# One-row product for c, constants in one transfer, another order on VectorE, first transfers on SyncE's queue: a hybrid attention and SSD layer on eight cores

## The chip, the cores and the metric

The kernel runs on one Trainium2 chip, on all eight of its NeuronCores, with the same program on each and other data. The metric is the time of one launch in microseconds, which is that of the slowest core. A kernel is run several times and the median is given; beside it stands one execution that the hardware profiler recorded, and its trace is what is read here.

## The reference, cut to what matters

One decoder layer over 1024 tokens of width 1024, all in fp32. A vector c shifts and scales the input; one projection feeds a latent attention of 8 heads (MLA) and a state-space branch of 16 heads (Mamba-2 SSD, chunks of 128 tokens); both are gated, joined, projected back and added to the input under a layer norm.

```python
mod = c @ w_ada + b_ada                       # shift, scale, gate: 3 x 1024
u = x * (1.0 + scale) + shift
q_lat, kv_lat, z_attn, xbc, dt_raw, z_ssm = split(u @ w_in)   # 384, 320, 1024, 1536, 16, 1024
# attention: q = rms(q_lat) @ w_qb, k and v = rms(c_kv) @ w_kvb, rope on 64 columns, causal softmax
o_attn = mla_branch(...) * silu(z_attn)
# SSD: causal convolution of 4 taps, dt = softplus(dt_raw + dt_bias), da = -dt * exp(a_log)
xbc = silu(causal_depthwise_conv(xbc, conv_w, conv_b)); xs, bm, cm = split(xbc)
y_diag = einsum((cm @ bm) * exp(segment sums of da), xs * dt)  # inside the last chunk
y_off = einsum(cm, states of the chunks before, exp(cumulated da))
o_ssm = rms((y_diag + y_off + xs * d_skip) * silu(z_ssm)) * ssm_norm_g
mixed = concat(o_attn, o_ssm) @ w_out
return layer_norm(2 ** 0.25 * x + gate * mixed)
```

## The kernel before, in words

**Tiling.** Each core computes the 128 output rows of one chunk. It gets the tokens up to and including its own chunk, padded in front to 1024 columns (`real` marks those that are not padding), as eight chunks with its own the last (OWN), and repeats for all of them what its rows depend on: keys, values, convolution and states.

**Products.** TensorE multiplies fp32 numbers as three products of rounded halves, high x high, low x high and high x low (`three`, L506 to L508). So each operand is split: ScalarE copies a weight block from `raw` to `wh` (the "split", `high`, L938), GpSimd subtracts and writes `wl` (`low`, L466; VectorE in the first stage). Blocks of 128 x 512 weights stream through three `raw` slots and five split slots. SyncE issues a block's transfer when the block before it in its slot is split; ScalarE splits block b when TensorE has used block b - 5. The last blocks, those of w_out, have four extra slots as well (`more`).

**Order of the work.** It is written out by hand for each engine, and semaphores hold them together. In order:

- *Start.* GpSimd fills constants. SyncE's queue brings c as 128 x 8 columns (`ccol`); VectorE makes eight diagonal 128 x 128 tiles of it (`diag`), and two products with a matrix of ones (L519) write c into all 128 rows of PSUM, from where ScalarE copies it (`crow`). Around them TensorE runs warm-up products (`warm`, L514). Meanwhile ScalarE's queue brings the constants by column (`colv`), the first weight block and the first input tile, the tile in two halves.
- *First stage*, k = 0 to 7: VectorE's `modulation` (L1302) turns the k-th rows of w_ada and `crow` into shift and scale, ScalarE (`uh`, L953 and L957) and VectorE make u and its low half, and TensorE multiplies it with the first four tiles of xbc (L535 to L547). With k = 2 ScalarE issues three more transfers: `rows` (dt_bias, a_log, d_skip and the rope frequencies, one row sent to all partitions), `real`, and `posi` (positions).
- *Keys and values' latents* (`kvs`), then the middle part: a list of blocks for TensorE, MID: C (two tiles of xbc for one chunk), Z (gates and query latent), X[j, a] (tile j of xbc, half a), Q (the query's second product). Between blocks TensorE has small jobs, by the table `gaps`: `turn_x(j)` (L659) transposes tile j after its convolution; `states(j)` (L674) multiplies the weighted tokens into the chunk's state; `segments`, `turn_rope_keys`, `turn_query_latent` (L647), `turn_keys` share one bank of PSUM and come one after the other.
- The other engines follow this list. For tile j ScalarE makes the last tap of the convolution (`last_tap`, L997), VectorE the other three (`conv`, L1394), ScalarE `silu` (L1002), numbered so that silu(i) is that of tile i - 2; after turn_x(j) VectorE multiplies by the token weights (`weighted(j)`, xw, L1488) and ScalarE copies the own chunk (`own_x(j)`, xs, L1071) and the state (`keep_state(j)`, L1075). ScalarE's jobs stand before or after the split that belongs to a block, by the calls `before(m, job)` and `after(m, job)`. A change of function on ScalarE can need a table load (L1126).
- `segment_exp` (L1079) takes the exponential of 16 segment matrices `gd`, with a table load ahead of it and one behind; `segment_weights` (L1509) multiplies them; `ssm_inside(g)` (L758) uses them. The keys are turned by the rope in `k_tmp` and `kr` (L1469, L1474), the query in `q_tmp` (L1576). `keys_high` and `keys_low` (kth, ktl, L1521), `query_latent_high` and `query_latent_low` (qth, qtl, L1097, L1527) split what TensorE transposed. `y_skip` is xs times d_skip.
- *Absorbed query, scores, softmax, values, head outputs*, in four pairs of heads, with the products of w_out between them; then the gate and the layer norm.

## Time and profile before

| | us |
|---|---|
| median of 3 runs | 350.13 (348.73 to 350.17) |
| the profiled execution | 348.68 |
| its span on the slowest core, 5 | 346.9 |
| its spans on the eight cores | 339.8 to 346.9 |

| engine, core 5 | busy us | share of the span |
|---|---|---|
| TensorE, products (PE) | 323.4 | 93% |
| TensorE, weight loads (PEld) | 277.9 | 80% |
| VectorE (DVE) | 219.8 | 63% |
| ScalarE (ACT) | 160.3 | 46% |
| GpSimd (POOL) | 139.2 | 40% |
| transfers | 51.32 MB | mean 148 GB/s |

The span is the time from the first to the last instruction of a core; the time of the execution is a little longer. Busy shares are means over all stages. A wait is an engine's idle time, put down to what ended it; in a wait's row stand the total, how often, and the longest, in us. The granted clock (PEclk) is that of TensorE: 1.00 is 2.4 GHz, 0.50 is 1.2 GHz. Each core fetches its own copy of all weights.

### The profile page before, as it was taken

What the parts mean: (1) busy time and instruction counts of PE and PEld (TensorE: products, weight loads), DVE (VectorE), ACT (ScalarE), POOL (GpSimd) and SP (SyncE); (2) the same over time, 40 slices, a digit from 0 to 9 for tenths busy, and PEclk for the clock granted to TensorE, in tenths of its full rate; (3) what the DMA queues carried; (4) which work ended last, traced back from release to release, by engine and by line L of the source; (5) the groups of instructions that cost most, each with busy time, mean ns of one, the idle gap of its engine ahead of it and who ended that gap; (6) DMA issues with size and microseconds to landing.
All of it is one profiled execution on the core that took longest, in us unless ns stands there. A gap on an engine that the chain in (4) does not pass through costs nothing.

```text
span 346.9 us, 4792 instructions; the slowest of 8 cores (339.8 to 346.9 us)
## 1 busy us (share of the span) xinstructions
PE 323.4 (93%) x1790; PEld 277.9 (80%) x1790; DVE 219.8 (63%) x361; ACT 160.3 (46%) x275; POOL 139.2 (40%) x118
## 2 busy tenths in 40 slices
PE   7999899999999799999999989969999999999980
PEld 4888678999988587888888878859788979898850
DVE  2796898999679971295524044596695435363846
ACT  2332337850653517443435675643464352656440
POOL 1000000620347873597876837502410250737522
PEclk9999999999999989999999999998999999999997
DMA  7998996111124632344454324627378184647501
GB/s 181 320 325 232 334 329 236 54 27 43 40 81 124 152 91 61 95 148 123 124 142 131 111 70 151 208 77 179 115 208 248 52 223 150 179 125 190 175 0 60
DMA packets 22230, 51.32 MB, mean 148 GB/s; under 512 B 3008, under 2 KB 4160, under 8 KB 21952
## 3 DMA queue, kind: packets, MB, share of 16 engines
q1 hardware_dynamic: 19904, 44.90, 43.9%
q10 hardware_dynamic: 2304, 6.12, 5.7%
q8 instruction: 14, 0.23, 0.3%
q14 instruction: 8, 0.07, 0.1%
HBM read 50.49 MB, written 0.52 MB: 147 GB/s over the span
## 4 chain that ended last, share of the span: by engine, by line
PE 48%; DVE 21%; DMA 17%; ACT 6%; issue 3%; POOL 2%; SPq 2%; POOLq 0%; DVEq 0%; ACTq 0%
PE banks L506 12%; PE banks L507 12%; PE banks L508 12%; DMA kv_raw<-w_kv 5%; DMA wada<-w_ada_rows 5%; DVE cx L1394 4%; DMA xin<-xt 4%; PE banks L674 3%; DVE cxk L1394 2%; DVE gd L1509 2%; PE banks L659 2%; PE banks L839 2%; POOL wl L466 1%; DMA raw<-w_out 1%; PE banks L758 1%
## 5 line engine op out<-in xcount | busy, mean ns | idle before, releaser
L466 POOL TENSOR_TENSOR wl<-raw,wh 128x512 fp32r<-128x512 f32 (+1 forms) x81 | 107.4, 1342 | 173.3 <-ACT wh L938 173.3
L938 ACT ACTIVATE wh<-raw 128x512 fp32r<-128x512 f32 (+1 forms) x91 | 55.0, 618 | 87.2 <-PE banks L508 31.6
L506 PE MATMUL banks<-uh,wh 128*128 128x512 f32 (+1 forms) x112 | 42.9, 383 | 0.6 <-POOL wl L466 0.6
L508 PE MATMUL banks<-uh,wl 128*128 128x512 f32 (+1 forms) x112 | 42.0, 375 | 0.0
L507 PE MATMUL banks<-ul,wh 128*128 128x512 f32 (+1 forms) x112 | 42.0, 375 | 0.0
L1394 DVE SCALAR_TENSOR_TENSOR cx<-banks,colv_sb,cx 128x1023 f32<-128x1023 f32 (+2 forms) x21 | 26.9, 1282 | 0.7
L1302 DVE CUSTOM_DVE_ANT_0 wada<-wada,crow,colv_sb 128x1024 f32<-128x1024 f32 x16 | 19.9, 1282 | 9.5 <-ACT crow L947 5.2
L546 PE MATMUL banks<-ul,wh 128*128 128x512 f32 x64 | 25.0, 390 | 0.4 <-DVE ul L1347 0.4
L547 PE MATMUL banks<-uh,wl 128*128 128x512 f32 x64 | 24.9, 389 | 0.0
L506 PEld LDWEIGHTS banks<-uh,wh 128*128 128x128 f32 x112 | 21.1, 188 | 4.3 <-POOL wl L466 0.9
L508 PEld LDWEIGHTS banks<-uh,wl 128*128 128x128 f32 x112 | 21.1, 188 | 3.9
L507 PEld LDWEIGHTS banks<-ul,wh 128*128 128x128 f32 x112 | 21.1, 189 | 3.4
L466 POOL TENSOR_TENSOR wl<-more,wh 128x512 fp32r<-128x512 f32 x11 | 14.8, 1356 | 22.1 <-ACT wh L938 22.0
L506 PE MATMUL banks<-wkvh,uh 128*128 128x336 f32 x64 | 20.4, 319 | 0.0
L508 PE MATMUL banks<-wkvh,ul 128*128 128x336 f32 x64 | 20.3, 317 | 0.0
L507 PE MATMUL banks<-wkvl,uh 128*128 128x336 f32 x64 | 20.2, 316 | 0.0
L506 PE MATMUL banks<-pth,ckh 128*128 128x256 f32 x64 | 18.3, 286 | 0.0
L508 PE MATMUL banks<-pth,ckl 128*128 128x256 f32 x64 | 18.1, 283 | 0.0
L507 PE MATMUL banks<-ptl,ckh 128*128 128x256 f32 x64 | 18.1, 283 | 0.0
L1632 DVE TENSOR_TENSOR ptl<-banks,pth 128x512 fp32r<-128x512 f32 x16 | 10.3, 685 | 11.8 <-ACT pth L1220 11.8
L674 PEld LDWEIGHTS banks<-xw,btok 128*128 128x128 f32 x112 | 13.5, 192 | 3.6 <-DVE xw L1488 1.9
L540 PE MATMUL banks<-uh,wh 128*128 128x512 f32 x56 | 14.1, 394 | 2.2 <-ACT uh L957 2.2
(259 smaller groups left out, 764.4 us busy)
## 6 DMA issues: line engine op xcount, KB each, us to landing
raw<-w_z SPq DMA_DIRECT2D x32, 256.0 KB, 2.7
wada<-w_ada_rows SPq DMA_DIRECT2D x7, 1024.0 KB, 15.0
raw<-w_out SPq DMA_DIRECT2D x18, 256.0 KB, 5.0
raw<-w_xbc SPq DMA_DIRECT2D x16, 256.0 KB, 2.7
wgate<-w_gate ACTq DMA_DIRECT2D x8, 512.0 KB, 6.8
xin<-xt SPq DMA_DIRECT2D x7, 512.0 KB, 15.2
more<-w_out SPq DMA_DIRECT2D x14, 256.0 KB, 5.7
raw<-w_qb SPq DMA_DIRECT2D x9, 256.0 KB, 2.8
```

The lines of the kernel that those rows point to most:

```text
L466: pool.tensor_tensor(lo, raw_of(b), hi.bitcast(F32), ALU.subtract).then_inc(w_split, 1)
L506: pe.matmul(dst, ah, bh, start=start, stop=False)
L507: pe.matmul(dst, ah, bl, start=False, stop=False)
L508: return pe.matmul(dst, al, bh, start=False, stop=stop)
L540: pe.matmul(bk(2 * t + n), h[:, t * P:(t + 1) * P], uh[:, k, n * HB:(n + 1) * HB], start=False, stop=False)
L546: pe.matmul(bk(2 * t + n), h[:, t * P:(t + 1) * P], ul[:, k, c], start=False, stop=False)
L547: mm = pe.matmul(bk(2 * t + n), l[:, t * P:(t + 1) * P], uh[:, k, c], start=False, stop=k == KT - 1)
L674: mm = pe.matmul(bk(7)[:, (j % 4) * P:(j % 4 + 1) * P], btok[:, c, g * P:(g + 1) * P], xw[:, j % 2, c, :], start=c == 0, stop=c == PRIOR - 1)
L938: act.activation(split_to(b)[0], raw_of(b), ACT.Copy).then_inc(w_hi, 1)
L1302: ins = dve.tensor_tensor_reduce(a, a, crow[:], 1.0, colv[:, col + k:col + k + 1], ALU.mult, ALU.add, accum_out=modc[:, 8 * part + k:8 * p ...
L1394: ins = dve.scalar_tensor_tensor(o, src[:, k:k + S] if i == 0 else src[:, 0:S - back], tap(k), o, ALU.mult, ALU.add)
L1632: dve.tensor_tensor(ptl[:, 4 * q:4 * q + 4, c], bk(4 + q).rearrange("p (t l) -> p t l", t=4), pth[:, 4 * q:4 * q + 4, c].bitcast(F32), ALU ...
```

## The change

- *Start.* c comes as one row of 1024 into the buffer of the diagonal tiles, and the two products have one row of ones and one row of c as operands; VectorE's diagonals go. TensorE's warm-up waits for the matrix of ones alone, which GpSimd now fills first, and for the five constants only later; nine warm products stand ahead of the products for c and eight behind, where six and fourteen stood. The transfer of `ccol` goes behind the first stage's. The first input tile, now whole, and the first weight block go from ScalarE's queue to SyncE's.
- *Constants.* `rows`, `real` and `posi` become columns of `colv`, which grows from 81 to 177 columns; the three transfers at k = 2 go.
- *VectorE.* The keys' rope, now `turned_keys`, moves from behind the norm of kvs to behind segments(1); `segment_weights` from between keys_low(1) and keys_low(2) to ahead of query_latent_low; weighted(7) ahead of absorbed_low(0); absorbed_low(1) forward and y_skip back.
- *ScalarE.* keep_state(0) moves ahead of the split at X[3,0]; last_tap(9) ahead of keys_high(2); segment_exp and its two table loads from the block before X[6,1] to X[5,1]; silu(9) ahead of turned_query(1).
- *TensorE.* turn_x(7) moves ahead of ssm_inside(0). The values' product writes its two halves to two banks and signals each; ScalarE copies and the head products start by half.
- *Slots.* The late blocks of w_out use the four extra slots first and then the raw slots, not the other way round.

```diff
-WARM = (6, 14, 6, 3)
+WARM = (9, 8, 6, 3)
...
+        rows, real = colv[:, NCOL:NCOL + NROW], colv[:, NCOL + NROW:NCOL + NROW + CH]
+        posi = colv[:, NCOL + NROW + CH:NCOL + NROW + 2 * CH].bitcast(I32)
...
-                q = (MORE0 + turn) % NRAW if turn < NRAW else turn
+                q = NRAW + turn if turn < NMORE else (MORE0 + turn - NMORE) % NRAW
...
-            sp.dma_start(ccol[:], c_in_d).then_inc(c_in, 16)
+            sp.dma_start(c_row, c_row_d).then_inc(c_row_in, 16)
             for k in range(KT):
                 ada_weights(k)
                 first_inputs(k)
+            sp.dma_start(ccol[:], c_in_d).then_inc(c_in, 16)
...
+            pool.memset(ones[:], 1.0).then_inc(ones_ready, 1)
             ch.link(pool.memset(ident[:], 0.0))
...
-            pe.wait_ge(consts, 5)
+            pe.wait_ge(ones_ready, 1)
...
             warm(WARM[0])
-            pe.wait_ge(c_diag, 1)
+            pe.wait_ge(c_row_in, 16)
             for n in range(2):
-                pe.matmul(bk(6 + n), ones[:], diag[:, n * HB:(n + 1) * HB], start=True, stop=True).then_inc(c_spread, 1)
+                pe.matmul(bk(6 + n), ones[0:1, :], c_row[:, n * HB:(n + 1) * HB], start=True, stop=True).then_inc(c_spread, 1)
             warm(WARM[1])
+            pe.wait_ge(consts, 5)
...
+            turn_x(7)
             ssm_inside(0)
             absorb(1)
-            turn_x(7)
...
-                mm.then_inc(pv_ready, 1)
+                    mm.then_inc(pv_ready, 1)
...
-            act.dma_start(raw_of(0), weight_source(0)).then_inc(w_in[0], 16)
-            act.dma_start(xin[:, 0, 0:HB], xt_in[0, :, 0:HB]).then_inc(x_first, 16)
-            act.dma_start(xin[:, 0, HB:S], xt_in[0, :, HB:S]).then_inc(x_in[0], 16)
...
-                if k == 2:
-                    act.dma_start(rows[:], rows_in[0].partition_broadcast(P)).then_inc(const_in, 16)
-                    act.dma_start(real[:], real_in).then_inc(const_in, 16)
-                    act.dma_start(posi[:], pos_in_d).then_inc(const_in, 16)
...
-            after(AT_X[3, 0], keep_state, 0)
+            before(AT_X[3, 0], keep_state, 0)
...
+            after(AT_X[7, 1], last_tap, 9)
             after(AT_X[7, 1], keys_high, 2)
-            after(AT_X[7, 1], last_tap, 9)
-            after(AT_X[6, 1] - 1, table, "natural_log_exp_and_others")
-            after(AT_X[6, 1] - 1, segment_exp)
-            after(AT_X[6, 1] - 1, table, "silu_and_others")
+            after(AT_X[5, 1], table, "natural_log_exp_and_others")
+            after(AT_X[5, 1], segment_exp)
+            after(AT_X[5, 1], table, "silu_and_others")
...
             segments(1)
+            turned_keys()
             weighted(2)
...
             rope_keys_low(1)
+            segment_weights()
             query_latent_low()
...
             keys_low(1)
-            segment_weights()
             keys_low(2)
```

**VectorE behind the norm of kvs.** The place is the start of the middle part, where kvs are normed (L1463 before, L1451 after), the token weights made (wdec), tiles 0 and 1 weighted (xw), the C-B products masked (bct), tile 2 convolved (cx) and the first segments taken (gd). Before:

```order
L1463 TENSOR_TENSOR kvs<-kvs,rr 128x8x256
L1469 TENSOR_TENSOR k_tmp<-kvs,cs 128x256 x4
L1474 TENSOR_TENSOR kr<-k_tmp 128x8x32 x4
L1479 TENSOR_TENSOR wdec<-wdec,dt 128x112
L1488 TENSOR_TENSOR xw<-banks,wdec 128x512
L1488 TENSOR_TENSOR xw<-banks,wdec 128x384
L1495 TENSOR_TENSOR bct<-banks,tri_u 128x256
```

And now:

```order
L1451 TENSOR_TENSOR kvs<-kvs,rr 128x8x256
L1468 TENSOR_TENSOR wdec<-wdec,dt 128x112
L1477 TENSOR_TENSOR xw<-banks,wdec 128x512
L1477 TENSOR_TENSOR xw<-banks,wdec 128x384
L1484 TENSOR_TENSOR bct<-banks,tri_u 128x256
...
L1492 TENSOR_SCALAR gd<-banks,a_own 128x128 x8
L1458 TENSOR_TENSOR k_tmp<-kvs,cs 128x256 x4
L1463 TENSOR_TENSOR kr<-k_tmp 128x8x32 x4
```

The eight instructions of the keys' rope went from ahead of the token weights to behind the first eight segments, past the weighting of tiles 0 and 1 and the convolution of tile 2.

**ScalarE from X[5,1] to the block before X[6,1].** The rows begin with the splits that end with the one at X[5,1] (wh), the copy of tile 4's own chunk (xs) and the last tap of tile 5 (cx). Before:

```order
L938 ACTIVATE wh<-raw 128x512 x4
L1071 ACTIVATE xs<-banks 128x128
L997 ACTIVATE cx<-banks,colv_sb 128x1024
L938 ACTIVATE wh<-raw 128x512 x3
L1109 ACTIVATE za<-banks 128x512
...
L938 ACTIVATE wh<-raw 128x512 x3
L1126 ACT_TABLE_LOAD
L1079 ACTIVATE gd<-gd 128x2048
L1126 ACT_TABLE_LOAD
L1097 ACTIVATE qth<-banks,colv_sb 128x128 x3
```

And now:

```order
L941 ACTIVATE wh<-raw 128x512 x4
L1067 ACTIVATE xs<-banks 128x128
L993 ACTIVATE cx<-banks,colv_sb 128x1024
L1122 ACT_TABLE_LOAD
L1075 ACTIVATE gd<-gd 128x2048
L1122 ACT_TABLE_LOAD
L941 ACTIVATE wh<-raw 128x512 x3
L1105 ACTIVATE za<-banks 128x512
```

The exponential of the segments and the two table loads stood ahead of the copies of the query's latent (qth), and stand now behind the tap of the convolution (cx), ahead of three splits.

## Rows read from the trace of the kernel before

**Rows 1.** Spans and mean granted clocks of three cores.

```profile
core 4: 345.4 us, clock 0.986
core 5: 346.9 us, clock 0.985
core 6: 339.8 us, clock 0.990
```

**Rows 2.** Waits of TensorE on core 5: engine, line, what ended them, total, times, longest.

```profile
PE banks L758 <- DVE ktl L1521: 2.7, 1, 2.7
...
PE banks L659 <- ACT xs L1071: 2.3, 1, 2.3
PE banks L540 <- ACT uh L957: 2.2, 2, 1.7
PE banks L674 <- DVE xw L1488: 1.3, 1, 1.3
PE banks L674 <- ACT state L1075: 0.8, 1, 0.8
```

**Rows 3.** Waits of TensorE on core 4.

```profile
PE banks L540 <- ACT uh L957: 2.8, 1, 2.8
...
PE banks L506 <- ACT xs L1071: 2.0, 1, 2.0
```

**Rows 4.** Windows, core 5: us, busy PE PEld DVE ACT POOL, PEclk, DMA share, GB/s.

```profile
28.00:32.00 4.00, 4.00 (x19) 3.30 (x19) 3.24 (x5) 1.25 (x1) 0.00 (x0) 1.00 0.68 134
121.20:124.50 3.30, 3.30 (x13) 2.85 (x11) 2.52 (x4) 0.60 (x2) 2.42 (x2) 0.50 0.31 78
233.90:237.20 3.30, 3.30 (x17) 3.30 (x17) 2.16 (x6) 0.00 (x0) 0.00 (x0) 0.50 1.00 328
```

**Rows 5.** The same window of core 6.

```profile
28.00:32.00 4.00, 4.00 (x20) 3.30 (x19) 3.40 (x5) 1.57 (x2) 0.00 (x0) 1.00 0.95 303
```

**Rows 6.** Timeline of TensorE, core 5, start: start, duration, what, count, [idle before, releaser].

```profile
2.42 2.93 PE L514 MATMUL banks<-tri_u,ones 128*128 128x128 f32 x12 [2.42 <-POOL bns L461]
5.14 3.58 PE L519 MATMUL banks<-uf,ones 128*128 128x512 f32 x4
```

**Rows 7.** Timeline of VectorE, core 5, behind the norm of kvs.

```profile
110.71 4.70 DVE L1469 TENSOR_TENSOR k_tmp<-kvs,cs 128x256 f32<-128x256 f32 x4
115.45 2.54 DVE L1474 TENSOR_TENSOR kr<-k_tmp 128x256 f32<-128x256 f32 x4
...
119.30 1.16 DVE L1488 TENSOR_TENSOR xw<-banks,wdec 128x512 f32<-128x512 f32 x2
```

**Rows 8.** Timeline of ScalarE, core 5.

```profile
118.54 0.62 ACT L938 ACTIVATE wh<-raw 128x512 fp32r<-128x512 f32 x1
...
125.59 0.26 ACT L1071 ACTIVATE xs<-banks 128x128 f32<-128x128 f32 x1
...
181.86 0.63 ACT L938 ACTIVATE wh<-raw 128x512 fp32r<-128x512 f32 x1 [3.58 <-PE banks L508]
...
189.85 0.63 ACT L938 ACTIVATE wh<-raw 128x512 fp32r<-128x512 f32 x1 [2.33 <-DMA raw<-w_xbc]
...
197.28 1.28 ACT L1126 ACT_TABLE_LOAD   x1
198.57 1.92 ACT L1079 ACTIVATE gd<-gd 128x2048 f32<-128x2048 f32 x1
...
281.19 0.63 ACT L938 ACTIVATE wh<-raw 128x512 fp32r<-128x512 f32 x1 [2.65 <-DMA raw<-w_out]
```

**Rows 9.** Timeline of VectorE, core 5, around the last keys.

```profile
220.98 6.35 DVE L1509 SCALAR_TENSOR_TENSOR gd<-gd,dt,bct 128x128 f32<-128x128 f32 x16
...
232.61 1.42 DVE L1576 TENSOR_TENSOR q_tmp<-qf,cs 128x256 f32<-128x256 f32 x4
```

**Rows 10.** Timeline of TensorE, core 5, ahead of X[6,1].

```profile
193.82 0.49 PE L647 MATMUL banks<-ident,qlat 128*128 128x128 f32 x3
```

**Rows 11.** Wait of VectorE on core 5 at the low halves of the query's latent.

```profile
DVE qtl L1527 <- ACT qth L1097: 11.0, 1, 11.0
```

More of the change, by code:

```diff
@@ L111, in build_program @@
     c_in_d = dram("c_cols", [P, KT])
-    colv_in = dram("colv", [P, NCOL])
-    rows_in = dram("rows", [1, NROW])
+    c_row_d = dram("c_row", [1, D])
+    colv_in = dram("colv", [P, NCOL + NROW + 2 * CH])
     long_in = dram("long_rows", [4, D])
@@ L143, in build_program @@
         limit = nc.sbuf_usable_end
-        (ident, ones, tri_u, tri_s, colv, rows, ccol, real, posi, posf, modc, cs, dtv, dte, dt, aa, wdec,
+        (ident, ones, tri_u, tri_s, colv, ccol, posf, modc, cs, dtv, dte, dt, aa, wdec,
          a_own, exp_a, ss, rr, mx, nmx, sm, rinv, yss, bns, xrc), e = at(base, [
             ("ident", [P, P], F32), ("ones", [P, P], F32), ("tri_u", [P, P], F32), ("tri_s", [P, P], F32),
-            ("colv_sb", [P, NCOL], F32), ("rows_sb", [P, NROW], F32), ("ccol", [P, KT], F32), ("real", [P, CH], F32),
-            ("posi", [P, CH], I32), ("posf", [P, CH], F32), ("modc", [P, 16], F32),
+            ("colv_sb", [P, NCOL + NROW + 2 * CH], F32), ("ccol", [P, KT], F32), ("posf", [P, CH], F32), ("modc", [P, 16], F32),
             ("cs", [P, CH, 2, HALF], F32), ("dtv", [P, CH, SSM_H], F32), ("dte", [P, CH, SSM_H], F32),
@@ L393, in first_inputs @@
             def first_inputs(k):
[L394 to L396 removed]
+                if k > 0:
+                    weights(k)
                 if k >= 3:
@@ L1187, in _ @@
             keys_high(3)
+            silu(9)
             turned_query(1)
             absorbed_high(0)
-            silu(9)
             absorbed_high(1)
@@ L1463, in _, with turned_keys @@
             dve.tensor_tensor(v, v, rr[:].unsqueeze(2).to_broadcast([P, CH, KVLAT]), ALU.mult).then_inc(ck_ready, 1)
-            dve.wait_ge(cs_ready, 1)
-            lo, hi = kvs[:, :, KVLAT:KVLAT + HALF], kvs[:, :, KVLAT + HALF:KVLAT + ROPE]
-            cos, sin = cs[:, :, 0, :], cs[:, :, 1, :]
-            for i, (a, b) in enumerate(((lo, cos), (hi, sin), (hi, cos), (lo, sin))):
-                m = ch.mark(dve.tensor_tensor(k_tmp[:, i], a, b, ALU.mult))
-            ch.need(m)
-            for copy in range(2):
-                for half, op in ((0, ALU.subtract), (1, ALU.add)):
-                    o = copy * ROPE + half * HALF
-                    ins = dve.tensor_tensor(kr[:, :, o:o + HALF], k_tmp[:, 2 * half], k_tmp[:, 2 * half + 1], op)
-            ins.then_inc(kr_ready, 1)
+            def turned_keys():
+                dve.wait_ge(cs_ready, 1)
+                lo, hi = kvs[:, :, KVLAT:KVLAT + HALF], kvs[:, :, KVLAT + HALF:KVLAT + ROPE]
+                cos, sin = cs[:, :, 0, :], cs[:, :, 1, :]
+                for i, (a, b) in enumerate(((lo, cos), (hi, sin), (hi, cos), (lo, sin))):
+                    m = ch.mark(dve.tensor_tensor(k_tmp[:, i], a, b, ALU.mult))
+                ch.need(m)
+                for copy in range(2):
+                    for half, op in ((0, ALU.subtract), (1, ALU.add)):
+                        o = copy * ROPE + half * HALF
+                        ins = dve.tensor_tensor(kr[:, :, o:o + HALF], k_tmp[:, 2 * half], k_tmp[:, 2 * half + 1], op)
+                ins.then_inc(kr_ready, 1)
             def weights_of_tokens():
@@ L1582, in _ @@
             ins.then_inc(q_rope, 1)
+            weighted(7)
             absorbed_low(0)
-            weighted(7)
-            dve.wait_ge(xs_copied, CH)
-            by_head = lambda v: v.rearrange("p (h d) -> p h d", d=64)
-            dve.tensor_tensor(by_head(y[:]), by_head(xs[:]), rows[:, R_DSKIP:R_DSKIP + SSM_H].unsqueeze(2).to_broadcast([P, SSM_H, 64]),
-                              ALU.mult).then_inc(y_skip, 1)
+            absorbed_low(1)
             for q in range(2):
@@ L1606, in row_max @@
                 dve.tensor_scalar(nmx[:, h:h + 1], mx[:, h:h + 1], -1.0, None, ALU.mult).then_inc(s_max, 1)
-            absorbed_low(1)
+            dve.wait_ge(xs_copied, CH)
+            by_head = lambda v: v.rearrange("p (h d) -> p h d", d=64)
+            dve.tensor_tensor(by_head(y[:]), by_head(xs[:]), rows[:, R_DSKIP:R_DSKIP + SSM_H].unsqueeze(2).to_broadcast([P, SSM_H, 64]),
+                              ALU.mult).then_inc(y_skip, 1)
             dve.wait_ge(y_skip, 1)
```

62 lines of the change are left out of this document (26 added, 36 removed).

## The prediction

> **What bounds the kernel now.** I began with the spans of the cores: the launch lasts as long as its slowest core, core 5, which needs 346.9 us where core 6 needs 339.8 and core 4 needs 345.4 [rows 1]. All eight run the same instructions, so those 7 us are waits and clock, not work. Next the waits of TensorE on core 5: beyond its warm-up it stood still for 2.7 us before ssm_inside(0), 2.3 before turn_x(1), 2.2 in the first stage, 1.3 and 0.8 before two of the state products [rows 2]. On core 4 the same places read differently: 2.8 in the first stage, and 2.0 for own_x(1) a few products behind turn_x(1) [rows 3]. Between these places TensorE is the bound, so a term counts only if it shortens a wait of TensorE, its clock, or the ends of the span. The windows of core 5 give two more things [rows 4]: in 28:32 the transfers reach 134 GB/s, against 328 in 233.9:237.2, and the granted clock is 0.50 (1.2 GHz) in 121.2:124.5 and 233.9:237.2, each right behind one of the long waits. 3.3 us at half clock cost half their work, 1.7 us. Core 6 has 303 GB/s in 28:32 [rows 5].
>
> **The change, part by part.** The profiled execution took 348.68 us with a span of 346.9, so 1.8 us lie around it; it stands 0.4% under the median of the three runs, 350.13. The sum is made against 348.68, on core 5 first.
>
> *Start.* TensorE no longer waits for GpSimd's five constants (2.42) but for the ones alone, the first of GpSimd's fills, which I put at 1.1, an estimate within those 2.42. Its first 12 passes, six warm products, take 2.7 us, 0.45 each [rows 6]; nine of them from 1.1 end at 5.2, and the product that spreads c began at 5.14 before. So removing VectorE's eight diagonal products, which lay beside the warm-up, brings nothing. The one-row product streams the same 512 columns as before, so its 3.58 us stay. Only if the clock rises sooner, because warm-up began sooner, does it shrink, by 1.8 at most. With x(0) and w(0) on SyncE's queue in front of the second wada, x(0) arrives whole and w(0) a little later. Bounds 0 and -1.8; I take -0.3, since the later inputs set the end of this stage anyway.
>
> *First stage.* The three transfers for rows, real and posi go; colv grows from 324 to 708 bytes a partition but stays at the very start. Core 5 lost (328-134) x 4 us = 0.78 MB in 28:32 [rows 4], 2.4 us at 328 GB/s, just while the rows transfer ran, and the next input made TensorE wait 2.2 [rows 2]. I take -2.2. Core 6 sent the same rows and lost little [rows 5], so the low end is 0.
>
> *turned_keys moved behind segments(1).* Its 4.70 us of k_tmp and 2.54 of kr stood from 110.71 to 117.99, and weighted(0) behind them ended at 119.30 + 1.16 = 120.46 [rows 7], with own_x(0)'s copy behind it and TensorE's 2.3 us of waiting for that [rows 2]. Without them weighted(0) is done 7.3 us sooner, by about 114. But own_x(0) still stands in ScalarE's order behind the split that ends at 119.16 [rows 8]: with its own 0.26, 119.4 in place of 120.7. So TensorE still waits about 1.0 of the 2.3. Then X[3,0] needs own_x(1), which came at 125.59 [rows 8] out of the chain of splits and weight loads, which the change leaves alone; core 4 waits 2.0 for it [rows 3]. So 2.3 + 1.7 (clock) become 1.0 + 2.0: -1.0. Bounds -4.0 and 0. At its new place it runs beside GpSimd, too. Its cover there is some 5 us, until ScalarE's own_x(2). The products for the query, four of the same shape, took 1.42 in all with GpSimd idle [rows 9], against 4.70 for k_tmp while GpSimd split weights. With kr the new place costs 3 (twice 1.42) to 7 us (4.70 + 2.54); I take 5, at no cost to TensorE, and at 7 about 2 us.
> The Trainium skill (GPSIMD Engine Reference, its table of SBUF interfaces) says that GpSimd shares SBUF interfaces with VectorE, and that VectorE instructions with two SBUF inputs contend. That speaks against a place beside GpSimd's splits; the two rows agree with it, and by it the 7 us hold and this term is -1.0 + 2.
>
> *keep_state(0) ahead of the split.* The 0.8 before states(1) goes [rows 2]. But turn_x(2) needs silu(4), and that stands behind a split of 0.63, the copy of the latent keys and a table load of 1.28 [rows 8], all of which the copy of the state now delays by its own quarter microsecond; I estimate that TensorE arrives half a microsecond early there. -0.3, bounds -0.8 and 0.
>
> *segment_exp and its two table loads* go from the block before X[6,1] to right behind X[5,1]. Where they were, query_latent_high waited for them, weighted(5) behind it, and TensorE 1.3 [rows 2]: gone. At the new place X[5,1] ends at 181.86, where ScalarE splits X[6,0], and the tap of the convolution follows, to 183.8; now come 1.28 + 1.92 + 1.28 = 4.5 us [rows 8]. Everything behind them on ScalarE is queued: the splits of three Z blocks, through them GpSimd's low halves, through them the weight transfer for X[6,1] that ScalarE already waited for until 189.85 [rows 8], the rope copy behind that, and silu(7). TensorE needs the last two at 193.82 [rows 10]; the split of 189.85 and the rope copy behind it, another 0.6, end at about 191, so there are some 2.5 us of slack. 4.5 less 2.5: +2.0, bounds 0 and +4.6. With the 1.3 that goes, net +0.7.
>
> *segment_weights forward.* Its 6.35 us stood between two ktl [rows 9] and pushed conv(9) and the last ktl, for which TensorE waited 2.7 and then ran at half clock, 1.7. At the new place, ahead of qtl, VectorE waited 11.0 us for ScalarE [rows 11], which covers it. turn_x(7) and silu(9) forward fill the rest. -4.3, bounds -4.4 and -2.
>
> *Slots for w_out, head outputs, the skip product.* At 281.19 ScalarE waited 2.65 for a w_out block before it could copy probabilities [rows 8]; that block now has one of the extra slots and is fetched early. The head products start on the first of two halves. Each gives a few tenths: -1.0 together, bounds 0 and -1.5. absorbed_low, weighted(7) and y_skip change places among work that TensorE does not wait for: 0.
>
> The sum on core 5: -0.3 - 2.2 - 1.0 - 0.3 + 0.7 - 4.3 - 1.0 = -8.4, so 340.3. But core 4 did not have the 2.7 and the half clock behind it. From 345.4 it loses 0.3 + 2.8 in the first stage [rows 3], nothing at X[3,0], 0.3, gains 0.7, and loses about 1.3 at the rest: -4.0, so 341.4 of span and 343.2 with the 1.8. The slowest core then lies between; **I forecast 342 us.**
>
> **The rivals.**
> *Slower: ScalarE blocked at X[5,1].* The 4.5 us delay a loop of three raw slots (split, low half, transfer, split). If transfers there are slow, the delay returns for each of the three, and TensorE falls to half clock behind it. To lose the gain of 8.4 + 0.7 it must cost 9.1, over 10.9 for slower by 0.5%: three rounds of a 3.6 us wait. With 11 to 13 the time is 351 to 353. Against it: the slack of 2.5 us in each round, and that the same 4.5 us one X block later cost 1.3.
> *The rows transfer was not the cause of the dip.* For: core 6 sent it too and has 303 GB/s there [rows 5]. Then 2.2 to 2.8 stay on the slow cores: 344.5.
> *Little or no cost at X[5,1], and no half clock anywhere.* 342 - 2 - 1.7 = 338.3. For: on core 6 the mean clock is 0.990, on core 5 it is 0.985 [rows 1].
> *All comes back.* ScalarE's order (own_x, silu, splits) may release TensorE no earlier than now, as with core 4's 2.0: only segment_weights and a part of the start remain, 346 to 349.
> *The change does not do what it says at the start:* c needs as long with one row as with the diagonal. That is my forecast already, and within 0.3.
>
> **How the numbers follow.** Forecast (340.5 to 343.5): 0.42. Dip stays (343.5 to 346): 0.23. No new cost: 0.20. All comes back: 0.09. Slower: 0.06. The range 338 to 347 holds the first three and a part of the fourth. About 0.5%, 1.75 us, is what a measurement can tell from no change: faster means under 348.4. Faster 0.42 + 0.23 + 0.20 + 0.03 = 0.88, same 0.07, slower 0.05.
>
> **What would show it.** Start: the spreading product begins near 5.2 again. First stage: no window under 250 GB/s in 24:36, and no wait of TensorE over 1 us for uh. turn_x(1): a wait of about 1.0 for own_x(0), then about 2 before X[3,0]. keep_state: no wait for the state before states(1). segment_exp: no wait for weighted(5) before states(5), and in its place about 2 us near turn_query_latent and turn_x(5). segment_weights: no wait over 0.5 before ssm_inside(0), clock 1.00 there. I am wrong if waits of over 4 us appear behind X[5,1], if the first stage does not end 2 us sooner on the slow cores, or if TensorE waits for weighted(2).

## The result: 344.3 us, 1.4% faster, and the profile after

The changed kernel took 0.986 of the time of the kernel before (95% interval 0.981 to 0.991); the profiled execution took 344.26 us where that of before took 348.68. Measured once more, in five rounds, the ratio was 0.985 (0.981 to 0.989), the median 345.57 us. Runs in which the cores of one die showed a lower clock and took some per cent longer (two of the first four here, one of e2) are left out. The forecast was 342 us, the range 338 to 347.

Spans of the cores of the changed kernel:

```profile
core 4: 339.1 us, clock 0.993
core 5: 341.6 us, clock 0.971
core 6: 339.8 us, clock 0.980
core 7: 342.5 us, clock 0.975
```

Core 5 lost 5.3 us [rows 1], core 4 lost 6.3, core 6 nothing. Yet the clock of core 5 is lower than before, 0.971 against 0.985. The waits of TensorE on core 5 (engine, line, what ended them; total, times, longest) show what went and what came:

```profile
PE banks L516 <- ACT wh L941: 2.8, 1, 2.8
PE banks L662 <- ACT cx L998: 2.4, 3, 1.1
PE banks L508 <- ACT xs L1067: 2.2, 1, 2.2
PE banks L516 <- POOL ones L452: 1.1, 1, 1.1
PE banks L650 <- DVE k L1504: 0.9, 1, 0.9
PE banks L662 <- ACT xs L1067: 0.8, 1, 0.8
```

Of [rows 2] the 2.7 for ktl, the 2.2 for uh and the 1.3 for xw are gone, and the 2.3 ahead of turn_x(1) (L662 now) has shrunk to 0.8. New are 2.8 in the warm-up for the first split, 2.2 ahead of X[3,0] for own_x(1), 0.9 for k ahead of turn_query_latent, and 2.4 in three places for silu. The windows of core 5 (us, busy time of PE, PEld, DVE, ACT, POOL, then granted clock, DMA share, GB/s):

```profile
8.00:12.00 4.00, 1.59 (x8) 1.29 (x7) 2.50 (x4) 0.41 (x1) 0.00 (x0) 0.50 0.98 319
12.00:16.00 4.00, 3.64 (x17) 3.67 (x18) 3.62 (x4) 1.63 (x3) 0.00 (x0) 0.50 1.00 327
...
28.00:32.00 4.00, 4.00 (x19) 3.30 (x18) 3.96 (x7) 1.66 (x2) 0.00 (x0) 1.00 1.01 325
195.30:198.60 3.30, 3.30 (x12) 2.81 (x11) 3.30 (x3) 1.37 (x3) 3.30 (x3) 0.50 0.34 93
```

The dip of [rows 4] in 28:32 is filled, 325 GB/s in place of 134. The half clock has moved: from 121 and 234 us to the start and to 195.3:198.6, right behind the 0.9 for k and a wait of 1.1 for silu(7).

One core says little here, since waits and clock differ from core to core and the slowest sets the time. So the trace's landmarks on TensorE, taken from all eight cores, make the table by which every run below is read (medians over the cores, and the largest where it says max). *start* is when the first product of the key and value latents starts, the end of the first stage; A is from turn_x(0) to turn_x(1), B to turn_x(2), C from turn_x(4) to turn_x(5), D to turn_x(6), E from there to the first scores, F from there to TensorE's last product; us.

```
kernel        start  (max)      A      B      C      D      E  (max)      F
before        61.02  63.63  21.46  16.66  18.88  20.20  26.28  31.67  93.19
after         60.10  61.32  20.20  16.91  20.93  20.24  26.07  26.79  91.41
e1            59.73  60.28  20.36  16.99  20.99  19.60  26.07  26.65  91.41
e2            60.39  60.66  20.83  17.04  21.10  20.22  26.07  26.09  91.39
e3            59.97  61.33  21.74  16.70  18.88  20.27  26.45  32.09  93.09
e4            59.80  61.24  20.47  17.01  21.28  18.64  26.39  32.16  91.43
e6            61.29  61.77  21.36  16.50  21.75  19.66  26.09  26.45  91.41
e7            60.61  61.72  20.49  16.94  21.15  20.15  26.14  27.20  92.60
e8            60.05  61.33  20.45  17.75  18.88  19.64  26.09  26.11  91.41
e9            60.63  61.26  20.02  13.86  21.11  20.22  26.07  27.38  91.41
e10           60.39  60.52  19.87  13.86  18.88  19.11  26.02  26.06  91.41
e11           59.53  60.87  19.97  13.86  18.88  18.56  26.01  26.02  91.43
e12           60.93  62.20  20.19  16.93  21.05  19.84  26.12  27.06  91.41
```

Before to after in these medians: start -0.9, A -1.3, B +0.25, C +2.05, D 0, E -0.2, F -1.8. They add up to -1.9, but medians of stretches hide what a few cores lose: the mean of the eight spans fell by 3.3 (344.1 to 340.8), since E fell by 3.9 to 5.6 on cores 2, 5 and 7 and by no more than 0.3 on any other. The slowest span fell by 4.4: the largest start fell by 2.3 and the largest E by 4.9.

How far do the rows repeat? e12 is the changed kernel again: within 0.1 of it in A, B, C, E and F, 0.4 in D, 0.8 in the start. Stretches that an edit does not touch scatter more in other runs: A reaches 20.83 (e2), B 17.75 (e8), D lies between 19.6 and 20.2 where segment_weights stays, the start between 59.8 and 61.3 where the first stage stays. So 2 us in C, 3 in B or 1 in F stand clear in one run; half a microsecond in A, B or D, or a whole one in the start, does not. Each of e1 to e9 gave one time of a launch: 345.0, 346.0, 350.1 and 349.1 us for e1 to e4 (352.3 for the kernel before beside them), 346.5, 346.0, 343.4 and 341.6 for e6 to e9 (350.3).

### The profile page after: what moved, and what is told of

Read it like the earlier page. It is cut to its first block, busy times and chain, and to the rows that moved or that the text cites. A ratio compares the mean times of both kernels' runs of the same rounds, so it can differ in the third digit from the quotient of the medians.

```text
span 342.5 us, 4768 instructions; the slowest of 8 cores (338.8 to 342.5 us)
## 1 busy us (share of the span) xinstructions
PE 321.5 (94%) x1784; PEld 278.8 (81%) x1784; DVE 218.2 (64%) x353; ACT 160.2 (47%) x275; POOL 139.0 (41%) x118
## 4 chain that ended last, share of the span: by engine, by line
PE 70%; DVE 8%; DMA 7%; ACT 6%; POOL 5%; issue 3%; SPq 0%; POOLq 0%; ACTq 0%; DVEq 0%
PE banks L508 15%; PE banks L509 14%; PE banks L510 14%; PE banks L549 4%; PE banks L550 4%; POOL wl L468 4%; PE banks L543 4%; DMA raw<-w_first 3%; DVE gd L1498 3%; DMA raw<-w_xbc 3%; PE banks L677 2%; DMA raw<-w_out 2%; ACT wh L941 2%; PE banks L662 1%; PE banks L516 1%
## 5 line engine op out<-in xcount | busy, mean ns | idle before, releaser
L468 POOL TENSOR_TENSOR wl<-raw,wh 128x512 fp32r<-128x512 f32 (+1 forms) x79 | 105.4, 1351 | 186.3 <-ACT wh L941 186.3
L941 ACT ACTIVATE wh<-raw 128x512 fp32r<-128x512 f32 (+1 forms) x89 | 53.2, 618 | 89.0 <-PE banks L510 32.4
L508 PE MATMUL banks<-uh,wh 128*128 128x512 f32 (+1 forms) x112 | 43.7, 390 | 2.2 <-ACT xs L1067 2.0
L509 PE MATMUL banks<-wkvl,uh 128*128 128x336 f32 x64 | 20.2, 316 | 0.0
L468 POOL TENSOR_TENSOR wl<-more,wh 128x512 fp32r<-128x512 f32 x13 | 16.6, 1300 | 5.1 <-ACT wh L941 5.1
L508 PE MATMUL banks<-wh,uh 128*128 128x512 f32 (+1 forms) x40 | 15.4, 385 | 0.0
L510 PE MATMUL banks<-wh,ul 128*128 128x512 f32 (+1 forms) x40 | 15.2, 379 | 0.0
## 6 DMA issues: line engine op xcount, KB each, us to landing
wada<-w_ada_rows SPq DMA_DIRECT2D x7, 1024.0 KB, 14.4
xin<-xt SPq DMA_DIRECT2D x8, 512.0 KB, 14.9
```

What stands on the lines that cost most here:

```text
L468: pool.tensor_tensor(lo, raw_of(b), hi.bitcast(F32), ALU.subtract).then_inc(w_split, 1)
L508: pe.matmul(dst, ah, bh, start=start, stop=False)
L509: pe.matmul(dst, ah, bl, start=False, stop=False)
L510: return pe.matmul(dst, al, bh, start=False, stop=stop)
L941: act.activation(split_to(b)[0], raw_of(b), ACT.Copy).then_inc(w_hi, 1)
```

## The experiments

Each kernel is the changed one with the edit shown, unless it says otherwise.

**e1: first weight block and first input tile back on ScalarE's queue.**

```diff
-                sp.dma_start(xin[:, k % 3], xt_in[k, :, 0:S]).then_inc(x_in[k % 3], 16)
-                if k == 0:
-                    weights(0)
+                if k > 0:
+                    sp.dma_start(xin[:, k % 3], xt_in[k, :, 0:S]).then_inc(x_in[k % 3], 16)
...
+            act.dma_start(raw_of(0), weight_source(0)).then_inc(w_in[0], 16)
+            act.dma_start(xin[:, 0], xt_in[0, :, 0:S]).then_inc(x_in[0], 16)
```

> The changed kernel with the first weight block and the first input tile (whole) back on ScalarE's queue; all else as changed. Theory: the changed kernel's first product of the first stage starts at 14.9 to 16.9 us instead of 12.9 to 13.6 because these two transfers now stand in SyncE's queue behind two halves of wada; with them back it starts at 13 to 13.6 on all cores, no half clock between 7 and 18 us, and the first product of the key and value latents, 58.9 to 61.3 us now, comes 2 to 3 us sooner on the cores that wait for the split (1, 3, 5, 6, 7). Rival: the transfers run at their limit from 8 us on, so a sooner start is given back in waits for later inputs; then that product stays within 0.7 us of where it is, and waits of TensorE for uh return.

The first product of the stage came at 13.5 to 15.1 us (14.9 to 16.9 in the changed kernel). The clock did not come out as forecast: on six cores the products for c took 3.78 at half clock, where core 5 of the changed kernel needed 1.98, and the clock rose only at 13.2 to 13.9 us. The latents began 0.4 sooner on the median core and 1.0 sooner on the last one; on core 6 TensorE waited 1.0 for uh again. So the rival holds for most of it. What is left lies within the scatter of this one run: the median start of the three runs with this edit (e1, e10, e11) is 59.9 on the mean, that of the eight runs without it 60.5, and the two groups overlap. When the eight input tiles landed (us, worked out from the trace) says why it is so little:

```
before core 4   12.2 14.5  17.9 23.8 30.1 38.5 43.6 49.2 54.8   (the first in two halves)
after core 5    10.9       17.8 23.1 29.1 35.2 40.8 46.0 51.2
e1 core 6       12.8       17.6 23.5 29.1 35.3 40.6 47.3 52.1
e3 core 4       12.4 14.5  18.9 23.9 30.2 35.6 41.2 46.9 52.5   (the first in two halves)
```

One tile and its weights need 5 to 7 us, whatever the start; the last lands at 51.2 to 52.5 us in the three rows below that of the kernel before. The Trainium skill (DMA: Bandwidth & Descriptors, Issuing engines are not separate DMA queues) says that transfers issued by several engines run on the same 16 engines and interleave. The trace agrees: with two queues (e1) the last tile landed at 51.5 to 53.0 us on the eight cores, with one (the changed kernel) at 50.9 to 51.9. What changes is the order: on its own queue the first weight block was split at 9.51 on core 6 and the first tile landed at 12.8; in SyncE's queue, on core 5, it was 11.59 and 10.9. One was gained for the other.

**e2: sixteen warm products behind the one-row product instead of eight.**

```diff
-WARM = (9, 8, 6, 3)
+WARM = (9, 16, 6, 3)
```

> The changed kernel with 16 warm products behind the one-row product in place of 8. Theory: TensorE's clock falls to 1.2 GHz at about 7.5 us because TensorE stands still from 9.2 to 12.4 us; with the gap filled the clock stays at 2.4 GHz, the first product of the first stage starts near 15 us instead of 16.2 on cores 1, 3, 5, 6 and 7, and the latents begin 1.0 to 1.5 us sooner there. Rival: the clock would fall or the inputs would be late anyway; then the latents begin within 0.5 us of now.

The latents began at 60.4 on the median core (60.1), so filling the gap this way brings nothing. The clock differed from core to core. On cores 2, 4 and 7 it was back at 2.4 GHz from 10.8 to 11.5 us on, and the stage's first product started at 14.4 to 14.8, as the theory has it. On the other five it rose only at 13.2 to 13.8: the products for c took 3.78 there, the sixteen products ran past the time at which the split was there, and the first product came at 16.5 to 16.9. The theory's cause does not fit the changed kernel's own trace: on core 5 the 128-column products follow each other every 0.112 us up to 7.5 and every 0.213 behind it, so the clock fell amid warm products, two microseconds ahead of the standstill.

The same trace shows what holds the stage's first product. Nine warm products (18 passes) stand between the wait for the first split and that product; the first half of u (uh) was ready at 12.92, but TensorE began these products at 12.36, at half clock, and the stage's first product could follow only at 16.19. Here are ScalarE's uh and TensorE's warm products on core 5 of the changed kernel, then the same products on core 2 of e2, at full clock:

```profile
12.12 0.80 ACT L953 ACTIVATE uh<-xin,modc 128x512 fp32r<-128x512 f32 x1
```

```profile
12.36 4.18 PE L516 MATMUL banks<-ones 128*128 128x128 f32 x18 [2.77 <-ACT wh L941]
16.19 2.82 PE L538 MATMUL banks<-uh,wh 128*128 128x512 f32 x8
```

```profile
12.38 2.25 PE L516 MATMUL banks<-ones 128*128 128x128 f32 x18 [0.30 <-ACT wh L941]
```

So the half clock costs 1.9 us here, and the place of the nine products behind the split the rest; on every core of the changed kernel the first product follows them at once, 1.4 to 3.3 us after uh was ready. No run takes them out.

**e3: the kernel before with the constants packed into one transfer, and nothing else.**

```diff
-                if k == 2:
-                    act.dma_start(rows[:], rows_in[0].partition_broadcast(P)).then_inc(const_in, 16)
-                    act.dma_start(real[:], real_in).then_inc(const_in, 16)
-                    act.dma_start(posi[:], pos_in_d).then_inc(const_in, 16)
```

> The kernel before with only the constants packed into colv, so without the three transfers at k = 2. Theory: the transfer of one row to all partitions causes the window of 134 to 175 GB/s in 28:32 us on cores 1, 3, 4, 5 and 7; without it no window under 250 GB/s there, no wait over 1 us for uh behind it, and the latents begin at 58.5 to 59.5 us on all cores (58.8 to 63.6 before). Rival: the dip has another cause (waits of the queue for buffers); then the latents still begin at 61 to 63 us on those cores.

On core 4, which had 175 GB/s in 28:32 in the kernel before, the window reads now:

```profile
28.00:32.00 4.00, 4.00 (x19) 3.13 (x18) 3.04 (x7) 1.88 (x2) 0.00 (x0) 1.00 0.99 333
```

Without those three transfers the dip is gone, on all eight cores: 303 to 333 GB/s in 28:32, where the kernel before had 134 to 206 on five. The latents began at 60.0 on the median core, 1.05 sooner, and not at 58.5 to 59.5: the theory's cause is right and its size was too large. How large it is on the median core, one run of each kernel doesn't show, since the start scatters by more than one microsecond; the largest start was 63.6 before and 62.2 or less in all twelve runs without the three transfers. E and F are as before.

**e4: segment_weights back between keys_low(1) and keys_low(2).**

```diff
             rope_keys_low(1)
-            segment_weights()
...
             keys_low(1)
+            segment_weights()
```

> The changed kernel with segment_weights back between keys_low(1) and keys_low(2), segment_exp left at X[5,1]. Theory: its place was what made TensorE wait ahead of ssm_inside(0); the wait for the last ktl comes back with 2 to 3 us and half clock behind it on some cores, so 2 to 4.5 us are lost between X[7,1] and scores(0). It also takes away the 9.4 us beside GpSimd ahead of query_latent_low, so the 0.6 to 0.8 us waits for weighted(5) on cores 2, 4 and 7 go. Rival: the rest of the new order (last_tap and silu(9) sooner, turn_x(7) sooner) alone removed that wait; then the loss is under 1 us.

Both are right, on different cores. On the median core E is 26.4 for 26.1, a loss of 0.3. On core 4 it is 32.2 and on core 2 29.3, and core 4 sets the launch with 347.3. The wait, 3.1 on both, stands in another place than in [rows 2], at turn_x(7), where conv(9) and silu(9) are late behind segment_weights (the row holds three places, the longest is this one), and on core 4 half clock follows it:

```profile
PE banks L662 <- ACT cx L998: 5.6, 3, 3.1
```

```profile
234.90:238.20 3.30, 3.30 (x17) 3.30 (x17) 2.45 (x6) 0.00 (x0) 0.00 (x0) 0.50 0.99 403
```

And D fell from 20.2 to 18.6 on six cores: ahead of the query's latent segment_weights has a price.

**e6: turned_keys back ahead of the token weights.**

```diff
             segments(1)
-            turned_keys()
...
                 ins.then_inc(kr_ready, 1)
+
+            turned_keys()
```

> The changed kernel with turned_keys back ahead of the token weights. Theory: behind the norm of kvs it delays weighted(0) by some 7 us and TensorE waits 2 to 2.5 us for own_x(0) ahead of turn_x(1); from turn_x(0) to turn_x(1) it takes 21.5 us again (median of the cores; 20.2 in the changed kernel, 21.5 before). The wait ahead of X[3,0], 1.6 to 2.2 us in the changed kernel and not there on most cores before, goes, since own_x(1) is bound by ScalarE's splits and not by when TensorE arrives; so the two together change by less than 1 us. Rival: own_x(1) follows weighted(1) and comes later as well; then both waits stand and 1.3 us or more are lost.

A rose by 1.2 and B fell by 0.4. On core 4 the wait ahead of turn_x(1) was 2.1 (0.8 in the changed kernel) and that ahead of X[3,0] 0.5 (1.7). So most of what the new place takes from turn_x(1) comes back at X[3,0], and the theory holds in its mechanism. The sum of the two medians is 0.75, which is no more than B alone scatters by (17.75 in e8, whose edit comes later): what the place of turned_keys is worth in all isn't shown.

**e7: raw slots first again for the late blocks of w_out.**

```diff
-                q = NRAW + turn if turn < NMORE else (MORE0 + turn - NMORE) % NRAW
+                q = (MORE0 + turn) % NRAW if turn < NRAW else turn
```

> The changed kernel with the late blocks of w_out in the raw slots first again. Theory: the order of the slots is worth a few tenths, and the head products by halves the rest of the 1.8 us that the stretch from the first scores to TensorE's last product got shorter (93.2 to 91.4 us, median of the cores); so 91.6 to 92.2 here. Rival: the slots are the larger part, because ScalarE's wait of 2.65 us for a w_out block held the copy of the probabilities; then 92.6 or more.

F was 92.6, so the rival holds: 1.2 of the 1.8 are the slots'. The other 0.6 is left for the head products by halves and the moves of absorbed_low and y_skip, which no run takes back. ScalarE's waits for w_out blocks on core 5, first of the changed kernel, then of this one:

```profile
ACT wh L941 <- DMA raw<-w_out: 3.3, 1, 3.3
...
ACT wh L941 <- DMA more<-w_out: 0.4, 1, 0.4
```

```profile
ACT wh L941 <- DMA raw<-w_out: 6.6, 3, 2.9
ACT wh L941 <- DMA more<-w_out: 2.0, 2, 1.6
```

**e8: segment_exp and its table loads ahead of the split at X[5,1].**

```diff
-            after(AT_X[5, 1], table, "natural_log_exp_and_others")
-            after(AT_X[5, 1], segment_exp)
-            after(AT_X[5, 1], table, "silu_and_others")
+            before(AT_X[5, 1], table, "natural_log_exp_and_others")
+            before(AT_X[5, 1], segment_exp)
+            before(AT_X[5, 1], table, "silu_and_others")
```

> The changed kernel with segment_exp and its two table loads ahead of the split at X[5,1], in ScalarE's idle time of 3.6 us while TensorE works on X[5,1], in place of behind that split. Theory: the 2.05 us that turn_x(4) to turn_x(5) got longer (18.9 before, 20.9 in the changed kernel, median of the cores) come from the three splits, the rope copy and silu(7) queued behind 4.5 us of table loads and exponential; with only 0.9 us sticking out of the idle time the stretch is 18.9 to 19.4, no wait for k or cx ahead of turn_query_latent and turn_x(5), and no half clock at 193 to 199 us. Rival: segment_weights, 9.4 us on VectorE between the rope keys and the query's latent, holds it; then it stays at 20.5 or more.

C is 18.88 again on every core, and no core has half clock there. The timeline of ScalarE, first of the changed kernel on core 5 (turn_x(4) at 173.6), then of this one on core 4 (turn_x(4) at 174.4; start, duration, engine, line, what; idle time before and what ended it):

```profile
182.12 1.28 ACT L1122 ACT_TABLE_LOAD   x1
183.41 1.91 ACT L1075 ACTIVATE gd<-gd 128x2048 f32<-128x2048 f32 x1
185.34 1.28 ACT L1122 ACT_TABLE_LOAD   x1
186.64 1.68 ACT L941 ACTIVATE wh<-raw 128x512 fp32r<-128x512 f32 x3
...
191.33 0.63 ACT L941 ACTIVATE wh<-raw 128x512 fp32r<-128x512 f32 x1 [2.54 <-DMA raw<-w_xbc]
191.87 0.58 ACT L1079 ACTIVATE k<-banks 128x512 fp32r<-128x512 f32 x1
...
193.73 1.05 ACT L998 ACTIVATE cx<-cx 128x1024 f32<-128x1024 f32 x1
```

```profile
177.47 1.28 ACT L1122 ACT_TABLE_LOAD   x1
178.77 1.92 ACT L1075 ACTIVATE gd<-gd 128x2048 f32<-128x2048 f32 x1
180.70 1.28 ACT L1122 ACT_TABLE_LOAD   x1
182.00 0.63 ACT L941 ACTIVATE wh<-raw 128x512 fp32r<-128x512 f32 x1
...
183.78 1.15 ACT L941 ACTIVATE wh<-raw 128x512 fp32r<-128x512 f32 x2
...
189.68 0.63 ACT L941 ACTIVATE wh<-raw 128x512 fp32r<-128x512 f32 x1 [1.81 <-DMA raw<-w_xbc]
190.22 0.58 ACT L1079 ACTIVATE k<-banks 128x512 fp32r<-128x512 f32 x1
```

In the first, three splits wait behind the second table load until 186.64, so the transfer of w_xbc for X[6,1] lands late, its split comes at 191.33, 17.7 behind turn_x(4), and the rope copy k and silu(7) (cx) queue behind that split. In the second the same 4.5 us fill the time in which ScalarE only waited for TensorE's X[5,1]; the splits behind it start at 183.78, and that for X[6,1] comes 15.3 behind turn_x(4). segment_weights stayed where it was, so the rival falls.

**e9: own_x(0), own_x(1) and silu(4) ahead of the splits.**

```diff
-            after(AT_X[2, 1] + 1, own_x, 0)
+            before(AT_X[2, 1] + 1, own_x, 0)
...
-            after(AT_X[3, 0] - 1, own_x, 1)
-            after(AT_X[3, 0], latent_keys_high)
+            before(AT_X[2, 1] + 1, table, "silu_and_others")
+            before(AT_X[3, 0] - 1, own_x, 1)
             before(AT_X[3, 0], keep_state, 0)
-            after(AT_X[3, 0], table, "silu_and_others")
-            after(AT_X[3, 0], silu, 4)
+            before(AT_X[3, 0], silu, 4)
+            after(AT_X[3, 0], latent_keys_high)
```

> The changed kernel with own_x(0), own_x(1) and silu(4) ahead of the splits they stood behind, the silu table loaded ahead of them, and the copy of the latent keys behind silu(4). Theory: the waits of 0.8 ahead of turn_x(1), 1.6 to 2.2 ahead of X[3,0] and 0.9 ahead of turn_x(2) are ScalarE's order, each job being ready while a split ahead of it waits for a transfer or for TensorE; turn_x(0) to turn_x(1) falls from 20.2 to 19.4, turn_x(1) to turn_x(2) from 16.9 to 14.0 to 14.5, and no half clock at 120 to 128 us: 3 to 4 us in all. Rival: VectorE (weighted(1) and the convolution) releases them no sooner; then under 1 us.

B fell by 3.05 to 13.86, on every core to under 14.1, A by 0.2 (0.8 expected, and 0.2 is within the scatter). No core has half clock at 120 to 128 us. ScalarE on core 5:

```profile
121.53 0.26 ACT L1067 ACTIVATE xs<-banks 128x128 f32<-128x128 f32 x1
124.10 0.63 ACT L941 ACTIVATE wh<-raw 128x512 fp32r<-128x512 f32 x1 [2.31 <-DMA raw<-w_xbc]
124.64 0.26 ACT L1071 ACTIVATE state<-banks 128x128 f32<-128x128 f32 x1
124.79 1.05 ACT L998 ACTIVATE cx<-cx 128x1024 f32<-128x1024 f32 x1
```

own_x(1) is the first row: it runs at 121.53, ahead of a split that waits for its transfer until 124.10. In the changed kernel it ran at 124.84, behind that split, and before at 125.59 [rows 8]. silu(4), the last row, starts ten microseconds before the 134.82 of the changed kernel.

**e10: all of e1, e8 and e9, and the rope copies, keep_state(2) to (5) and silu(5) to (8) each ahead of the split of one block earlier. e11: the same with segment_weights in two halves. e12: the changed kernel once more.** The edit of e10 beyond e1, e8 and e9, then that of e11 beyond e10:

```diff
-                after(AT_X[j + 2, 0], keep_state, j)
-                after(AT_X[j + 2, 0], silu, 3 + j)
+                before(AT_X[j + 2, 0] - 1, keep_state, j)
+                before(AT_X[j + 2, 0] - 1, silu, 3 + j)
...
-                after(AT_X[5 + i, 0] - 1, rope_keys_high, i)
+                before(AT_X[5 + i, 0] - 1, rope_keys_high, i)
```

```diff
             conv(7)
+            segment_weights(0)
             rope_keys_low(1)
-            segment_weights()
...
             weighted(6)
+            segment_weights(1)
```

> The changed kernel with what the runs so far point to: own_x(0), own_x(1) and silu(4) ahead of their splits, segment_exp ahead of the split at X[5,1], the first weight block and input tile back on ScalarE's queue, and likewise the rope copies, keep_state(2) to keep_state(5) and silu(5) to silu(8) ahead of the split of the block before theirs. Theory: the gains add, since each is a wait of TensorE in a stretch of its own: 0.4 at the start, 0.2 and 3.0 from turn_x(0) to turn_x(2), 2.05 from turn_x(4) to turn_x(5), and fewer stretches at half clock: the sum of the stretches gives 335 to 338 us on the slowest core and 337 to 340 us for the launch, 6 to 7 less than the changed kernel's. Rival: the next queue of ScalarE or the transfers take it back; then 341 us or more.

> The same with segment_weights in two halves: the first ahead of the low halves of the rope keys, the second behind weighted(6). Theory: in the changed kernel segment_weights takes 9.4 us beside GpSimd ahead of the query's latent and makes TensorE wait 0.4 to 1.1 us for weighted(5), and now and then costs a stretch at half clock; in halves it fits VectorE's idle times, so turn_x(5) to turn_x(6) falls from 19.6 to 18.7 and the launch is 0.5 to 1.5 us below that of the run above. Rival: the first half delays the rope keys, and turn_x(4) to turn_x(5) gets longer by as much.

> The changed kernel once more, beside the two above on the same chip. Both theories expect what was measured: 0.986 of the kernel before, 343 to 346 us.

e10: 0.961 of the kernel before (0.957 to 0.966), 337.54 us. e11: 0.959 (0.956 to 0.963), 337.05 us. e12: 0.985, 345.57 us. The gains add as their stretches do: B and C in e10 are those of e9 and e8. e10 is 8.0 below e12, where 6 to 7 were expected; D is lower too, 19.11. e11 takes D to 18.56, on every core, and its first half costs C nothing. Its launch is 0.5 below e10's, but the times of the two overlap (336.5 to 337.3, 337.0 to 337.9), so the gain is shown in D alone. Its eight spans lie within 333.0 to 334.8, and no core has half clock outside the two ends, as none has in e10. VectorE on core 3 of e11:

```profile
184.41 2.67 DVE L1499 SCALAR_TENSOR_TENSOR gd<-gd,dt,bct 128x128 f32<-128x128 f32 x8
...
210.02 4.05 DVE L1499 SCALAR_TENSOR_TENSOR gd<-gd,dt,bct 128x128 f32<-128x128 f32 x8
```

## Why the prediction was right, and where its steps missed

The time lay in the range, faster was forecast and came, and the forecast was 2.3 us too low. That it came so near is in part luck: by the sums the span of core 5 would have been 338.5 and that of core 4 341.4; they were 341.6 and 339.1, errors of opposite sign, and the slowest was core 7 with 342.5, for which no sum was made. On core 5 the first stage gave -0.4, from there to turn_x(2) -1.3, to turn_x(6) +2.4, to the first scores -4.4, and from there to the end -1.6: the 5.3 us by which its span fell, where the sum had 8.4. By terms:

- **Start and first stage** (-0.3 and -2.2; measured -0.4 on core 5, -3.1 on core 4, -0.9 on the median, -0.1 in e12). The cause of the dip was named rightly (e3). Two steps missed. One is "w(0) a little later": the first split came at 11.59 in place of 9.25, TensorE stood still for 2.8 ahead of it, then made the nine warm products at half clock, and the stage's first product came 2.6 later (16.19, before 13.61), though uh was as early as before (12.92 and 12.84). The other is that "the later inputs set the end of this stage anyway": on core 5 the last tile landed 2.4 sooner (53.6, now 51.2), the size that was forecast, but TensorE ran from 16.19 to 60.56 without a wait, so its late start set the end and gave most of it back. With the early start returned (e1) it is the inputs that are late. By the sign that the prediction set itself, a first stage 2 us shorter on the slow cores, the term held on cores 3 and 4 (-2.3, -3.1) and failed on 1, 5 and 7 (-0.4 to -0.6). The products for c did not need as long as before on core 5: the clock rose at 4.1, and they ended at 6.7 in place of 8.7, which the wait for the split then took back.
- **turned_keys** (-1.0; -1.1 on core 5 as A and B together, -1.0 by the medians, which is hardly more than they scatter). The waits were forecast at 1.0 and about 2, and came at 0.8 and 2.2. At the new place k_tmp and kr took 6.0 for the 5 forecast, and hid, as no core waited for weighted(2):

```profile
136.12 1.43 DVE L1458 TENSOR_TENSOR k_tmp<-kvs,cs 128x256 f32<-128x256 f32 x4
137.58 4.59 DVE L1463 TENSOR_TENSOR kr<-k_tmp 128x256 f32<-128x256 f32 x4
```

 k_tmp runs here as fast as the query's [rows 9]: GpSimd starts a split at 136.48, but that split takes 2.22 us where one takes 1.3 alone, so it was GpSimd that waited. kr, which took 2.54 before [rows 7], waits beside the splits. So the rule that the prediction cites from the Trainium skill (GPSIMD Engine Reference, Specifications) fits both, but for k_tmp it was the other engine that paid; the 7 us and the +2 did not come.
- **keep_state** (-0.3; about 0 by its two waits, as no run has it alone). The wait of 0.8 for the state went, and silu(4) made TensorE wait 0.9 ahead of turn_x(2) instead. The step that missed is "TensorE arrives half a microsecond early": silu(4) came later than that.
- **segment_exp** (+2.0 at X[5,1]; +2.05 in C). Mechanism and size were right. The -1.3 that was to come back in D did not come: D stayed at 20.2, though e11 shows that 18.56 is possible. Two steps missed. Behind the waits for k and silu(7), 0.9 and 1.1 on core 5, the clock fell to half on five of eight cores between 193 and 200 us, and 3.4 us of it cost 1.7. And where it did not fall, on cores 2, 4 and 7, TensorE waited 0.6 to 0.8 for weighted(5), which stood behind segment_weights.
- **segment_weights** (-4.3; -4.4 in E on core 5, -0.2 on the median). Right for the cores that had the wait, which cores 2, 5 and 7 of the profiled execution had. What missed is "which covers it": at the new place it took 9.4 us, not 6.35, and held weighted(5) (e4: D 18.6 without it on six cores).
- **Slots and head outputs** (-1.0, at most -1.5; -1.8 in F). Faster as forecast, but beyond its bound: the slots, put at a few tenths, are worth 1.2 by e7.
- **The rivals.** "The rows transfer was not the cause" fell with e3. "ScalarE blocked" and "no cost at X[5,1]" fell with C: one round of it, 2 us, not three and not none. "All comes back" was right at one place, X[3,0], where the moved wait took the name of own_x(1).

What stays open: why half clock follows the two waits near 193 us on five cores and not on three, and on other cores in other runs; why the clock falls at 7.5 us amid the warm products on some cores; and what the nine warm products behind the first split cost a kernel that leaves them out.

## What to carry to other kernels

A wait that an engine's order causes is not cured by speeding up what comes before it: look at what the released instruction stands behind in its own queue, and put jobs that are ready in front of instructions that wait for a transfer. A block of work that must go somewhere belongs ahead of a wait and not behind it: the same 4.5 us of table loads and exponential cost 2 us behind a split and nothing in front of it. And on eight cores count the worst core: putting segment_weights back (e4) cost 0.3 us in E on the median core and 3 to 4 us of the launch, 349.1 us beside 345.0 and 346.0 for e1 and e2.

## What the runs showed of the hardware

VectorE and GpSimd do not slow each other down evenly: in these rows they take turns. The timelines of VectorE and of GpSimd, changed kernel, core 5:

```profile
193.09 9.43 DVE L1498 SCALAR_TENSOR_TENSOR gd<-gd,dt,bct 128x128 f32<-128x128 f32 x16
```

```profile
193.75 1.36 POOL L468 TENSOR_TENSOR wl<-raw,wh 128x512 fp32r<-128x512 f32 x1 [0.44 <-ACT wh L941]
195.07 1.32 POOL L488 TENSOR_TENSOR ckl<-kvs,ckh 128x512 fp32r<-128x512 f32 x1
196.35 3.92 POOL L468 TENSOR_TENSOR wl<-raw,wh 128x512 fp32r<-128x512 f32 x3
```

GpSimd ran five instructions, and exactly five of VectorE's sixteen took 1.35 to 1.38 us each, each ending 0.15 behind one of GpSimd's; the other eleven, before and behind, took 0.34 to 0.36 and followed each other every 0.26. Even an instruction on one element per partition is held: the same line took 0.17 alone and 1.21 beside a split.

```profile
104.09 0.17 DVE L1366 TENSOR_TENSOR mx<-mx,ss 128x8 f32<-128x8 f32 x1
...
149.84 1.21 DVE L1366 TENSOR_TENSOR mx<-mx,yss 128x1 f32<-128x1 f32 x1
```

That is what the Trainium skill states (SBUF — State Buffer, SBUF: two separate sides): the port pair that both share is an exclusive lock for the whole instruction when VectorE reads two operands from SBUF and GpSimd reads SBUF as well. The rows agree, and they give the price: while GpSimd has instructions ready, each of VectorE's waits for one of them, so count GpSimd's instructions, not bytes. It can also fall on GpSimd, as the split of 2.22 us beside k_tmp shows. Here five of them added some 5 us to sixteen short instructions; in e11 one added 0.5 us to eight, and two added 1.9 to the other eight. That fewer and longer ones on VectorE would lose less is not shown.

A transfer of one 320-byte row to all 128 partitions, with two small ones behind it, went with a fall of core 5's stream from 326 to 134 GB/s between 24:28 and 28:32, to 134 to 206 on five cores and to 303 on core 6 [rows 5]; without the three it stayed at 303 to 333 on every core (e3). Which of the three does it, and why not on every core, isn't shown.
